# Dense FFN input split straight from the residual, with the norm's row factor applied to the up products

## The diff under test

In layer 0 the mixer's output is split into buffers of its own (OH, OL), with one VectorE instruction for each chunk instead of two. Behind each output unit ScalarE writes XH as the high part of x times the norm's weight, VectorE writes XL, and the square is made and added. The FFN's first unit starts without the row factor and waits chunk by chunk; the product with ones stands behind it. The first three FFN weight loads and splits no longer wait for the norm. VectorE multiplies the row factor into both up products of each pair, and Silu then works in SBUF. The meeting is gone.

```diff
+        def wo_first_act(a):
+            for k in range(KD):
+                a(nc.scalar.copy(OH[:, k, :], hmix[:, k, :]), S("wo_x_hi"))
+                if k < 3:
+                    wo_hi(a, k)
+            for c in range(KD):
+                if c + 3 < KD:
+                    wo_hi(a, c + 3)
+                if c == 6:
+                    ex_hi(a, 0, 0)
+                nc.scalar.wait_ge(S("wo_out"), c + 1)
...
+                a(nc.scalar.mul(XH[:, c, :], x[:, c, :], V("nffn", c)), S("ffn_norm_hi"))
+                if c == KD - 1:
+                    ex_hi(a, 0, 1)
...
+                a(nc.scalar.activation(squares[...], x[:, c, :], ACT.Square),
+                  S("ffn_norm_squares"))
+            ex_hi(a, 0, 2)
+            nc.scalar.wait_ge(S("ffn_norm_mean"), 1)
+            a(nc.scalar.activation(rstd, rstd, ACT.Sqrt), S("ffn_norm_root"))
...
+        def wo_first_dve(v):
+            ve.wait_ge(S("kv_outs"), 32)
+            for k in range(KD):
+                ve.wait_ge(S("wo_x_hi"), k + 1)
+                v(ve.tensor_tensor(OL[:, k, :], hmix[:, k, :], OH[:, k, :].bitcast(F32), ALU.subtract), S("wo_x"))
...
+            for c in range(KD):
+                ve.wait_ge(S("wo_done"), c + 1)
+                v(ve.tensor_tensor(halves(x[:, c, :]), halves(x[:, c, :]), two(2 * (c % 3)), ALU.add), S("wo_out"))
+                ve.wait_ge(S("ffn_norm_hi"), c + 1)
+                v(ve.scalar_tensor_tensor(XL[:, c, :], x[:, c, :], V("nffn", c), XH[:, c, :].bitcast(F32), ALU.mult, ALU.subtract),
+                  S("ffn_norm_done"))
+                if c:
+                    ve.wait_ge(S("ffn_norm_squares"), c + 1)
+                    v(ve.tensor_tensor(squares[:, 0, :], ...), S("ffn_norm_added"))
+            ve.wait_ge(S("ffn_norm_sum"), 1)
+            v(ve.tensor_scalar(halves(rstd), two(6), 1.0 / D, 1e-6, ALU.mult, ALU.add), S("ffn_norm_mean"))
+            ve.wait_ge(S("ffn_norm_root"), 1)
+            v(ve.reciprocal(rstd, rstd))
...
         def ex_act(a, e):
...
-                    a(ac.activation(halves(sg[:, f % 2, :]), two(0), ACT.Silu), S("ex_silu"))
+                    ac.wait_ge(S("ex_a"), e * FC + (f + 1))
+                    a(ac.activation(sg[:, f % 2, :], sg[:, f % 2, :], ACT.Silu), S("ex_silu"))
...
         def ex_pe(e):
...
-                    if f and w == 0:
-                        pe.wait_ge(S("ex_silu"), e * FC + f)
-                    if f and w == 1:
-                        pe.wait_ge(S("ex_h"), e * FC + (f + 2))
-                    unit_products(u % 3, KD, UNIT, XH, XL, 2 * w)\
+                    if f:
+                        pe.wait_ge(S("ex_b" if w else "ex_a"), e * FC + f)
+                    elif e == 0:
+                        pe.wait_ge(S("wo_out"), KD - 1 + w)
+                    unit_products(u % 3, KD, UNIT, XH, XL, 2 * w,
+                                  (lambda k: pe.wait_ge(S("ffn_norm_done"), k + 1)) if e == u == 0 else None)\
                         .then_inc(S("ex_unit_done"), 1)
+                    if e == u == 0:
+                        pe.wait_ge(S("ffn_norm_added"), KD - 1)
+                        wide(6, tb("ones"), squares[:, 0, :]).then_inc(S("ffn_norm_sum"), 1)
...
         def ex_dve(v, e):
...
+                v(ve.tensor_tensor(halves(sg[:, f % 2, :]), two(0), halves(rstd), ALU.mult), S("ex_a"))
...
+                v(ve.tensor_tensor(halves(h), two(2), halves(rstd), ALU.mult), S("ex_b"))
                 ve.wait_ge(S("ex_silu"), e * FC + (f + 1))
-                v(ve.tensor_tensor(halves(h), halves(sg[:, f % 2, :]), two(2), ALU.mult))
+                v(ve.tensor_tensor(h, h, sg[:, f % 2, :], ALU.mult))
                 v(ve.tensor_copy(HH[:, f, :], h))
                 v(ve.tensor_tensor(HL[:, f, :], h, HH[:, f, :].bitcast(F32), ALU.subtract), S("ex_h"))
...
@@ tensor engine, layer 0 @@
                         wo_pe()
-                        norm_pe("ffn_norm")
-                        meet(eng, "pe")
@@ sync engine @@
-                    eng.wait_ge(S("wo_split"), KD)
                     if l == 0:
-                        eng.wait_ge(S("ex_zeros"), 1)
                         for e in range(2):
                             ex_sp(e)
```

More of the change, by code:

```diff
@@ L200, in build @@
         SECOND = ("cmp_", "rope_", "at_", "sa_", "cw", "pages_", "qpages_", "qwin", "wo_", "w_out_", "ffn_norm", "moe_")
-        FFN_ONLY = ["ex_h", "ex_out_free", "ex_raw_free", "ex_raw_in_0", "ex_raw_in_1", "ex_raw_in_2", "ex_silu",
+        FFN_ONLY = ["ex_a", "ex_b", "ex_h", "ex_out_free", "ex_raw_free", "ex_raw_in_0", "ex_raw_in_1", "ex_raw_in_2", "ex_silu",
                     "ex_unit_done", "ex_w_hi", "ex_w_ready", "ex_zeros", "ffn_norm_squares", "ffn_norm_added", "ffn_norm_sum",
@@ L259, in build @@
         hl_buf = put_at("hl_buf", FC * T, place["cols"] + FC * T, F32R)
+        oh_buf = put_at("oh_buf", KD * T, place["cols"] + 7 * T, F32R)
+        ol_buf = put_at("ol_buf", KD * T, place["cols"] + 15 * T, F32R)
         split_buf = put_at("split_buf", 2 * T, place["h"], F32R)
@@ L295, in build @@
         cols = cols_buf[:, :].rearrange("p (k t) -> p k t", t=T)
+        OH = oh_buf[:, :].rearrange("p (k t) -> p k t", t=T)
+        OL = ol_buf[:, :].rearrange("p (k t) -> p k t", t=T)
         HB = h_buf[:, :].rearrange("p (m i c) -> p m i c", m=2, i=5)
@@ L536, in norm_act @@
             for k in range(KD):
-                if tag == "ffn_norm":
-                    ac.wait_ge(S("wo_out"), k + 1)
-                elif k % 4 == 0:
+                if k % 4 == 0:
                     ac.wait_ge(S(f"g_x{k // 4}"), 16)
@@ L2013, in wo_sp, with wo_act @@
                     .then_inc(S(f"w_out_{c % 2}"), 16)
-        def wo_act(a, turned=False):
+        def wo_act(a):
             for k in range(KD):
@@ L2023, in wo_act @@
                 wo_hi(a, c)
-                if turned and c >= 4:
+                if c >= 4:
                     moe_xt_act(a, c - 4)
+        def wo_first_act(a):
[9 more added lines that the diff above has]
+                nc.scalar.wait_ge(S("wo_out"), c + 1)
+                if c == 0:
+                    nc.scalar.wait_ge(S("wo_x"), KD)
+                a(nc.scalar.mul(XH[:, c, :], x[:, c, :], V("nffn", c)), S("ffn_norm_hi"))
+                if c == KD - 1:
+                    ex_hi(a, 0, 1)
+                if c >= 3:
+                    nc.scalar.wait_ge(S("ffn_norm_added"), c - 2)
+                a(nc.scalar.activation(squares[:, c if c == 0 else 1 + (c - 1) % 2, :], x[:, c, :], ACT.Square),
+                  S("ffn_norm_squares"))
+            ex_hi(a, 0, 2)
+            nc.scalar.wait_ge(S("ffn_norm_mean"), 1)
+            a(nc.scalar.activation(rstd, rstd, ACT.Sqrt), S("ffn_norm_root"))
         def wo_hi(a, c):
@@ L2043, in wo_pe, with wo_dve @@
                 b = 2 * (c % 3)
-                unit_products(c % 3, KD, UNIT, XH, XL, b,
+                unit_products(c % 3, KD, UNIT, OH, OL, b,
                               (lambda k: nc.tensor.wait_ge(S("wo_x"), k + 1)) if c == 0 else None)\
                     .then_inc(S("wo_done"), 1)
-        def wo_dve(v, sets=3):
+        def wo_first_dve(v):
+            ve = nc.vector
+            ve.wait_ge(S("kv_outs"), 32)
+            for k in range(KD):
+                ve.wait_ge(S("wo_x_hi"), k + 1)
+                v(ve.tensor_tensor(OL[:, k, :], hmix[:, k, :], OH[:, k, :].bitcast(F32), ALU.subtract), S("wo_x"))
+            ve.wait_ge(S("wo_residual"), 32)
+            for c in range(KD):
[6 more added lines that the diff above has]
+                    ve.wait_ge(S("ffn_norm_squares"), c + 1)
+                    v(ve.tensor_tensor(squares[:, 0, :], squares[:, 0, :], squares[:, 1 + (c - 1) % 2, :], ALU.add),
+                      S("ffn_norm_added"))
+            ve.wait_ge(S("ffn_norm_sum"), 1)
+            v(ve.tensor_scalar(halves(rstd), two(6), 1.0 / D, 1e-6, ALU.mult, ALU.add), S("ffn_norm_mean"))
+            ve.wait_ge(S("ffn_norm_root"), 1)
+            v(ve.reciprocal(rstd, rstd))
+        def wo_dve(v):
             ve = nc.vector
@@ L2056, in wo_dve @@
                 ve.wait_ge(S("wo_done"), c + 1)
-                b = 2 * (c % sets)
-                v(ve.tensor_tensor(halves(x[:, c, :]), halves(x[:, c, :]), two(b), ALU.add), S("wo_out"))
-                if sets == 2 and c >= 3:
+                v(ve.tensor_tensor(halves(x[:, c, :]), halves(x[:, c, :]), two(2 * (c % 2)), ALU.add), S("wo_out"))
+                if c >= 3:
                     moe_squares_dve(v, c - 3)
[L2061 to L2067, removed]
+            for k in range(KD - 3, KD):
+                moe_squares_dve(v, k)
         def grid(buf, at, a, b):
@@ L2534, in ex_sp, with ex_hi @@
                 sync.dma_start(raw(u % 3, nk_of(u)), src).then_inc(S(f"ex_raw_in_{u % 3}"), 16)
+                if e == 1 and u == 0:
+                    sync.wait_ge(S("ex_zeros"), 1)
                 if e == 1 and u < NBK:
```

(32 more changed lines are left out.)

## The program it belongs to

```python
def rmsnorm(x, w):
    y = xf * lax.rsqrt(jnp.mean(xf * xf, axis=-1, keepdims=True) + RMS_EPS)
    return (y * w.astype(jnp.float32)).astype(x.dtype)

def swiglu(x, w1, w3, w2):
    return (jax.nn.silu(x @ w1) * (x @ w3)) @ w2
...
x = x + jnp.concatenate([h_ml, h_rw, h_ns], -1).astype(dt) @ w_out[l]
xn2 = rmsnorm(x, norm_ffn_w[l])
if l % 2 == 0:
    ff = swiglu(xn2, ffn_w1[l // 2], ffn_w3[l // 2], ffn_w2[l // 2])
...
x = x + ff
```

## Where the time went without the edit

| what | value |
|---|---|
| median of 3 runs | 2856.9 us (2844.24 to 2858.02) |
| span of the profiled execution | 2850.7 us |
| TensorE matmul busy | 2468.7 us, 87% |
| VectorE, ScalarE, GpSimd busy | 59%, 39%, 13% |
| first output unit begins | 707.07 us |
| last output unit ends, first FFN unit begins | 766.70 us, 800.07 us |
| dense FFN ends | 1225.0 us |
| one split subtract of VectorE, SBUF to SBUF, undisturbed | 0.76 us |
| one weight split of GpSimd (128x1024) | 2.35 to 2.40 us |

### Its profile

The page is one execution under the profiler, slowest core; times in us unless marked ns, Lnnn a source line. Parts: engine busy times, 40 slices in busy tenths (PEclk is TensorE's granted clock), DMA queues, the critical chain, the costliest instruction groups (busy, mean ns, idle before and its releaser), DMA issues.

```text
span 2850.7 us, 39807 instructions
## 1 busy us (share of the span) xinstructions
PE 2468.7 (87%) x15802; PEld 2095.7 (74%) x15802; DVE 1668.5 (59%) x1990; ACT 1125.7 (39%) x1370; POOL 360.3 (13%) x160
## 2 busy tenths in 40 slices
PE   5996798698779999969977886979599999999993
PEld 5995686334779999969965863349488888888883
DVE  6853765524423122158627655243689898989895
ACT  4441000453222112134420004532577777777773
POOL 2330000000133333313310000002100000000001
PEclk9997888696889999989978986969799999999997
DMA  4220311300022343122203113001799999999993
GB/s 150 78 61 16 127 53 51 121 23 30 31 96 87 106 149 110 61 94 78 69 16 127 53 51 123 22 30 38 309 420 401 380 381 383 381 387 379 384 376 113
DMA packets 115995, 452.28 MB, mean 159 GB/s; under 512 B 12834, under 2 KB 47522, under 8 KB 86370
## 3 DMA queue, kind: packets, MB, share of 16 engines
q1 hardware_dynamic: 110882, 431.92, 41.3%
q0 software_dynamic: 2624, 9.44, 1.0%
q10 hardware_dynamic: 2304, 8.39, 0.7%
HBM read 415.00 MB, written 42.95 MB: 161 GB/s over the span
## 4 chain that ended last, share of the span: by engine, by line
PE 78%; DVE 12%; ACT 4%; issue 2%; DMA 2%; POOL 1%; another core or an unknown queue 1%; DVEq 0%; SPq 0%; ACTq 0%; POOLq 0%; PEldq 0%
PE ps_buf L508 31%; PE ps_buf L2334 12%; PE ps_buf L2338 6%; PE ps_buf L2365 6%; PE ps_buf L1161 3%; PE ps_buf L2371 3%; PE ps_buf L1196 2%; ACT arena L1735 2%; PE ps_buf L1651 2%; PE ps_buf L1685 1%; PE ps_buf L1149 1%; PE ps_buf L1838 1%; DVE h_buf L572 1%; PE ps_buf L2349 1%; DVE xl_buf L576 1%
## 5 line engine op out<-in xcount | busy, mean ns | idle before, releaser
L508 PE MATMUL ps_buf<-xh_buf,whl_buf 128*128 128x288 f32 x3648 | 663.2, 302 | 76.6 <-POOLq L165 40.5
L2456 DVE TENSOR_TENSOR ring_lo<-ring,high_buf 128x2048 fp32r<-128x2048 f32 (+2 forms) x288 | 594.4, 2108 | 51.7 <-ACT high_buf L2412 49.5
L508 PEld LDWEIGHTS ps_buf<-xh_buf,whl_buf 128*128 128x128 f32 x3648 | 549.6, 192 | 89.5 <-issue 65.0
L2412 ACT CAST high_buf<-ring 128x2048 fp32r<-128x2048 f32 (+2 forms) x288 | 503.0, 1764 | 127.2 <-PE ps_buf L2338 69.0
L508 PE MATMUL ps_buf<-xl_buf,whl_buf 128*128 128x288 f32 x1824 | 398.4, 300 | 0.0
L496 POOL TENSOR_TENSOR whl_buf<-arena,whl_buf 128x1024 fp32r<-128x1024 f32 (+1 forms) x114 | 294.1, 2579 | 602.1 <-ACTq L165 601.5
L493 ACT CAST whl_buf<-arena 128x1024 fp32r<-128x1024 f32 (+1 forms) x114 | 124.7, 1094 | 495.5 <-PE ps_buf L508 476.2
L508 PEld LDWEIGHTS ps_buf<-xl_buf,whl_buf 128*128 128x128 f32 x1824 | 299.0, 193 | 0.0
L2334 PE MATMUL ps_buf<-high_buf,xbh_buf 128*128 128x512 f32 (+1 forms) x768 | 289.8, 377 | 5.3 <-ACT high_buf L2412 5.3
L2334 PE MATMUL ps_buf<-high_buf,xbl_buf 128*128 128x512 f32 (+1 forms) x768 | 288.3, 375 | 0.0
L2338 PE MATMUL ps_buf<-ring_lo,xbh_buf 128*128 128x512 f32 (+1 forms) x768 | 196.1, 377 | 0.0
(11 more groups left out here) (519 smaller groups left out, 3395.8 us busy)
## 6 DMA issues: line engine op xcount, KB each, us to landing
ring<-d_moe_up SPq DMA_DIRECT2D x128, 1024.0 KB, 7.5
ring<-d_moe_dn SPq DMA_DIRECT2D x80, 1024.0 KB, 7.4
ring<-d_moe_up SPq DMA_DIRECT2D x64, 768.0 KB, 6.6
arena<-d_w_in SPq DMA_DIRECT2D x54, 512.0 KB, 3.6
arena<-d_w SPq DMA_DIRECT2D x44, 512.0 KB, 3.6
arena<-d_w SPq DMA_DIRECT2D x16, 704.0 KB, 4.0
arena<-d_pages_c SPq DMA_DIRECT2D x64, 128.0 KB, 2.1
cols_buf<-d_w_out SPq DMA_DIRECT2D x16, 512.0 KB, 3.6
```

Source lines behind the costliest of these rows:

```text
L508: last = nc.tensor.matmul(ps_buf[0:rows, b + a_, 0:HALF], w, m[:, a_ * HALF:(a_ + 1) * HALF], start=start, stop=stop)
L2412: ac.copy(high_part(n), ring[:, 2048 * slot:2048 * slot + unit_cols(n % BLOCK_UNITS)])\
L2456: ve.tensor_tensor(low_part(n), ring[:, at:at + unit_cols(n % BLOCK_UNITS)], high_part(n).bitcast(F32), ALU.subtract).then_inc(S("moe_lo"), 1)
```

## Measured

Faster: a run takes 1.3% less time than it did.

The kernel after takes 2814.15 us (median of 4 runs, 2810.29 to 2818.24), the kernel before 2852.32 us (median of 4, 2844.24 to 2858.02). The ratio is 0.9871 with a 95% interval of 0.9846 to 0.9897, so 29 to 44 us less. The span of the profiled execution falls from 2850.7 to 2815.0 us.

What follows compares the result with a forecast made beforehand. TensorE alone was taken to set the dense FFN's time. Some 31 us from the hole, about 2.7 from the clock and about 2.5 from the opening summed to 36 us saved, giving 2821 us, range 2808 to 2831.

Steps and rivals of the forecast that it cites:

- the hole: Between output projection and FFN, TensorE idles on the chain; the change fills it, some 31 of 33.4 us going.
- The first unit follows at once: At the FFN's start: chunk 7 needs about 2.6 us after 766.7, while seven chunks keep TensorE busy for 5.6.
- A wait of about 1 us: Behind the second FFN unit: factor's making ends near 781, when TensorE wants the gate's bank, a wait of about 1 us.
- TensorE no longer drops to half clock, 2.7 us: At the FFN's opening, 802 to 812 ran at 0.84; with the 2 us ahead it cost about 2.7 us.
- The opening, forecast at 2.5 us: Opening of the output projection: loses the copy of 0.46 us in each chunk, about 2.5 us.
- VectorE keeps up: In the FFN, VectorE's 2 more passes per pair of units, some 3.6 instead of 2 us of 12.8, still keep up.
- the subtract that had been named: In the FFN, VectorE's subtracts, stretched to 2.22 us beside GpSimd.
- The sum: Whole change: hole, clock and opening together save 36 us.

## Afterwards

### Why the prediction was right, and which of its terms was off

The time fell from 2852.3 to 2814.2 us (ratio 0.9871, 0.9846 to 0.9897). The main cause is that TensorE, which alone sets the time of the dense FFN, no longer stands idle while the norm's row factor is made. In the trace before it ended the projection at 766.7 us and began the FFN at 800.1; in the trace after it goes from one into the other, and from the last output unit's add to the FFN's last add it is 33.4 us less. That had been forecast: 31 us for the hole and 2.7 for the clock. The hole went from 33.35 us to the 2.55 that remain of it (product 1.25, wait 1.30), 30.8 us less, and the clock gave 2.6.

- **What the hole was made of.** Three runs split the 33.4 us by their traces; their whole times, in brackets, agree roughly. With only the weights early and the meeting gone, the kernel before became 7.3 us shorter in its trace (2843.0 us, against 2851.5). With chunk-by-chunk waits as well, the factor still in the split, it was 15.1 us shorter (2832.1 us). The kernel after, made to wait for the finished factor ahead of its first unit, gave back 13.8 us (2829.1 us, against 2814.2; the intervals of the two ratios to the kernel before, 0.9926 to 0.9962 and 0.9846 to 0.9897, do not overlap). So 18.3 us, more than half, could not be had by these steps while the factor stood in the split: the factor has to be off the operand for the splits to run behind each output unit (12.3 us, from 7.3 to 19.6) and for TensorE to run beside mean, root and reciprocal (13.8 us, of which about 3.5 come from a last square that stands behind a weight cast in the new order, and not from the factor).
- **"The first unit follows at once."** It did. GpSimd had the first FFN weight split at 756.2 us (753.80 and 2.40), ahead of the last output unit's end at 759.0. The last chunk's low part was done at 761.5 (760.68 and 0.82), 2.5 us after that end, where 2.6 had been forecast.
- **"A wait of about 1 us" for the gate's bank.** TensorE was to wait for the PSUM bank of the first gate product until the factor had been multiplied into it. It was 1.30 us, TensorE's only wait from there to the FFN's end.
- **"TensorE no longer drops to half clock, 2.7 us."** The granted clock stayed at 1.00, full speed, 2.4 GHz, through the whole passage. Before, while TensorE stood idle from 770.65 to 800 us, it had fallen to 0.51 in the mean, and it was 0.50, the level of 1.2 GHz, from the FFN's first product until 805 us. From that first product to the FFN's last add the kernel before took 424.98 us and the kernel after 422.39 without its product and wait: 2.6 us. With the wait for the factor put back the clock fell again, and 2.4 us went with it. The Trainium skill, "TensorE: Matmul & The Clock Gate", section "Part 1: The HAM clock gate", says that the array's slow state is its default and that activity lifts it; the traces agree, at 0.50 after the hole and 1.00 without one.
- **The opening, forecast at 2.5 us, is the term that was mis-sized.** The opening is the stretch from the first cast of the mixer's output to the first output unit's add to x, and the change takes VectorE's copy of 0.46 us out of each of its chunks. It gave 1.4 us (19.38 to 17.96 us), and putting the old opening back alone cost 1.44 in its trace. The step that failed was the assumption that VectorE's copies of 0.46 us set TensorE's pace to the end. VectorE did save 2.5 us: from its subtract of the fourth chunk to the last chunk's being ready it took 8.3 us before (712.39 to 720.72) and 5.9 after (706.04 to 711.89). But TensorE then worked through 709 to 712 without a gap at a clock of 0.50, and from the last chunk's being ready to the add to x took 2.4 us, against 1.3 before. The lower clock had become the limit, and it hides part of what VectorE saves.
- **"VectorE keeps up."** It did, at 132 us of work in 398, though what stretched most was not the subtract that had been named (2.22 us) but the cast (2.7 us). The two engines did hold each other up, GpSimd's split being 2.69 us in place of 2.40 where it met VectorE, but not so that TensorE waited: from 777 us to the end of the FFN it was full.
- **The sum.** 36 us had been forecast and the stage gave 34.8, the difference being mostly the opening. Measured whole, the medians differ by 38.2 us, and that the whole comes within 2.2 us of 36 is partly luck. The 3.4 us above 34.8 lie within the scatter of the parts outside, which alone moved by 8 to 9 us between traces. The absolute forecast of 2821 us also stood on a median of before of 2856.9, which became 2852.3 with one more run.

### What to carry to other kernels

When a per-row factor commutes with a product, put it on the result and not on the operand: the operand can then be prepared chunk by chunk behind its producer, and the reduction that gives the factor hides behind the first products. Price such a hole by what stands in it on the chain and add the clock that TensorE loses in it. Before choosing the large edit, split the hole by its releasers: here early weights without the meeting gave 7.3 of 33.4 us, and chunk order 7.8 more.

### What the runs showed of the hardware beyond the forecast

VectorE's stretching beside GpSimd's weight split fell on the instruction that met the split, and the change moved it from one to another. The groups of VectorE over the FFN, first of the kernel before and then of the kernel after (line, engine, operation, tiles, shapes, count, then busy us and mean ns, then idle us ahead):

```profile
L2586 DVE TENSOR_TENSOR hl_buf<-cols_buf,hh_buf 128x576 fp32r<-128x576 f32 x21 | 52.1, 2482 | 0.7
...
L2585 DVE CAST hh_buf<-cols_buf 128x576 fp32r<-128x576 f32 x21 | 9.7, 460 | 0.7
```

```profile
L2641 DVE CAST hh_buf<-cols_buf 128x576 fp32r<-128x576 f32 x21 | 56.8, 2705 | 0.7
...
L2642 DVE TENSOR_TENSOR hl_buf<-cols_buf,hh_buf 128x576 fp32r<-128x576 f32 x21 | 15.9, 757 | 0.7
```

Before, the subtract took 2482 ns in the mean and the cast 460; after, the cast, which has one input, took 2705 and the subtract 757. The two sum to 61.8 and 72.7 us: VectorE lost 11 us more to stretching, and none of it reached TensorE. One pair of the kernel after shows the order: GpSimd's split began at 788.36 us and took 2.69 us in place of 2.40, beside a VectorE product of two SBUF inputs that had begun at 788.03; the cast that followed at 788.82 ended at 791.36, 0.31 us behind the split's end. The Trainium skill, "SBUF — State Buffer", section "Who interferes with whom", says that a VectorE instruction with two SBUF inputs, and a cast in a two-port mode, contend with GpSimd, the later one blocking until the other is done. The durations agree for the subtract, and for the cast if it ran in such a mode, which no row shows; products that read PSUM and the factor stayed at 758 ns (21 of each in the kernel after).

The higher clock can also be granted when it does no good. In the kernel after the windows of the opening (from the first cast of the mixer's output to the first output unit's add) are, stretch, length, busy us of PE, PEld, DVE, ACT, POOL, then PEclk, DMA share, GB/s:

```profile
705.00:708.00 3.00, 0.79 (x5) 0.55 (x3) 1.96 (x1) 2.53 (x5) 2.36 (x1) 0.93 0.37 145
708.00:709.00 1.00, 0.63 (x4) 0.63 (x5) 0.85 (x2) 0.88 (x2) 0.00 (x0) 0.91 0.34 66
709.00:712.00 3.00, 3.00 (x14) 3.00 (x13) 2.45 (x4) 0.12 (x1) 0.00 (x0) 0.50 0.39 153
712.00:714.00 2.00, 2.00 (x16) 2.00 (x16) 0.00 (x0) 0.00 (x0) 0.00 (x0) 0.94 0.00 0
```

TensorE had 0.93 of full speed while it waited for operands (0.79 us of work in 3), then 0.50 for 3 us of solid work. The same opening code took 18.86 us in the trace of the kernel after made to wait for the factor, where this stretch is the same code. Its windows:

```profile
705.00:708.00 3.00, 0.84 (x4) 0.49 (x3) 2.03 (x1) 2.53 (x5) 2.36 (x1) 0.50 0.36 132
708.00:713.00 5.00, 4.69 (x19) 4.69 (x20) 3.24 (x5) 0.93 (x2) 0.00 (x0) 0.50 0.30 105
```

VectorE was as fast there: from the first cast to the last chunk's being ready it took 15.60 us in the kernel after and 15.68 in this one. The 0.9 us between 17.96 and 18.86 lies behind that, in TensorE, whose clock was 0.50 until 712 us in the one and beyond 713 in the other. The older opening took 19.38 to 20.02 us in four traces; the longest differs from the others in a wait of ScalarE for a weight's transfer, 3.91 us in place of 3.27 to 3.33.
